# Loading the first rows together, norming the first block alone, and storing the last tile from SyncE

## The diff under test

The loads of all four row blocks of tile 0 are issued one after the other, and SyncE's wait for the first weight unit moves behind them, ahead of the loads that `start_next` issues. The halo's norm runs through all three stages before the pipeline over the other eight blocks begins; the calls of `between` are counted from row block 0. The stores of the last tile's blocks go out from SyncE, with semaphores of their own, and SyncE waits for them at the end.

```diff
-    dsem_names = [...] + [f"x{i}" for i in range(3 * NBLK)] + [f"ost{i}" for i in range(4)]
+    dsem_names = [...] + [f"x{i}" for i in range(3 * NBLK)] + [f"{k}{i}" for i in range(4) for k in ("ost", "last")]
...
-            P.dma("pool", lambda e, hap=hap, r0=r0: e.dma_start(out=out_d.ap()[r0:r0 + 128, :], in_=hap), f"ost{s}",
+            last = t == NT - 1
+            P.dma("sp" if last else "pool", lambda e, hap=hap, r0=r0: e.dma_start(out=out_d.ap()[r0:r0 + 128, :], in_=hap),
+                  f"{'last' if last else 'ost'}{s}",
                   reads=keys, writes=[("out", t, b)])
...
     issued[0] = 1
-    load_rows(hb[0][:, 0, :], 128, 128, hkeys(0, 0))
-    P.raw_wait("sp", "w0", 16)
-    for b in range(1, NBLK):
-        load_rows(hb[0][:, b, :], 128 + b * 128, 128, hkeys(0, b))
+    load_tile(0)
     hold.append(1)
 
     def start_next():
...
         issued[0] = 2
+        P.raw_wait("sp", "w0", 16)
         cload(avec[:], avec_d.ap(), "avec")
...
         def between(i):
             if i == 0:
                 start_next()
-            if i == 4:
+            if i == 3:
                 start_rest()
-            if i > 0:
-                even_v(*blocks[i - 1], view, wk)
-        pipelined(norm_tasks(0, 0, g0) + norm_tasks(1, 0, g0), between)
+            even_v(*blocks[i], view, wk)
+        todo = norm_tasks(0, 0, g0) + norm_tasks(1, 0, g0)
+        for stage in todo.pop(0):
+            stage()
+        pipelined(todo, between)
         even_v(*blocks[-1], view, wk)
...
     finals = [(("d", f"ost{s}"), P.dma_tot.get(f"ost{s}", 0)) for s in range(4)]
+    lasts = [(("d", f"last{s}"), P.dma_tot.get(f"last{s}", 0)) for s in range(4)]
...
-            P.emit("sp", e, esem, dsems)
+            P.emit("sp", e, esem, dsems, final_waits=lasts)
```

More of the change, by code:

```diff
@@ L283, in _build @@
     esem = {e: es.enter_context(nc.semaphore(f"sem_{e}")) for e in ("pe", "act", "dve", "pool")}
-    dsem_names = ["c", "c2", "cc", "ci", "g0", "g1"] + [f"x{i}" for i in range(3 * NBLK)] + [f"ost{i}" for i in range(4)]
+    dsem_names = ["c", "c2", "cc", "ci", "g0", "g1"] + [f"x{i}" for i in range(3 * NBLK)] + [f"{k}{i}" for i in range(4) for k in ("ost", "last")]
     dsem_names += [f"t{i}" for i in range(NHN)]
```

## What the kernel has to compute

```python
def rmsnorm(x, g):
    y = xf * lax.rsqrt(jnp.mean(xf * xf, axis=-1, keepdims=True) + EPS)
    return (y * g.astype(jnp.float32)).astype(x.dtype)
...
    for layer in range(DEPTH):
        hn = rmsnorm(h, norm_mix_g[layer])
        if layer % 2 == 0:
            z = hn @ even_w_in[e]                                   # (B, S, 1536)
            za = jax.nn.gelu(z[..., :2 * A_WIDTH])
            u, v = za[..., :A_WIDTH], za[..., A_WIDTH:]
            zb = z[..., 2 * A_WIDTH:]
            ya = mixer_a(u, v, a_w_s[e], a_b_s[e], a_ln_g[e], a_ln_b[e])
            yb = mixer_b(zb, b_w_pool[e], b_scale[e])
            h = h + jnp.concatenate([ya, yb], axis=-1) @ even_w_out[e]
        else:
            ...
        h = h + swiglu(rmsnorm(h, norm_ffn_g[layer]), ffn_w_gate[layer], ffn_w_up[layer],
                       ffn_w_down[layer])
    return rmsnorm(h, final_norm_g)
```

## Baseline

| | |
|---|---|
| measured time, median of 3 | 2909.41 us (2725.39 to 2972.86) |
| profiled execution, its own time | 2724.2 us |
| span of its slowest core (core 5) | 2722.7 us (the others from 2707.1) |
| TensorE busy | 2613.2 us, 96% |
| VectorE, ScalarE, GpSimd busy | 58%, 26%, 10% |
| mean granted TensorE clock, by core | 0.988 to 0.992 |
| chain that ended last, by engine | PE 84%, DMA 8%, issue 3%, DVE 2% |

### One profiled run, no edit

The page is one execution under the profiler, slowest core; times in us unless marked ns, Lnnn a source line. Parts: engine busy times, 40 slices in busy tenths (PEclk is TensorE's granted clock), DMA queues, the critical chain, the costliest instruction groups (busy, mean ns, idle before and its releaser), DMA issues.

```text
span 2722.7 us, 38706 instructions; the slowest of 8 cores (2707.1 to 2722.7 us)
## 1 busy us (share of the span) xinstructions
PE 2613.2 (96%) x13106; PEld 1241.7 (46%) x13106; DVE 1570.8 (58%) x2362; ACT 717.5 (26%) x1243; POOL 281.9 (10%) x516
## 2 busy tenths in 40 slices
PE   6999889998999999999999999999999999999997
PEld 3584534443444444444444444444444444444443
DVE  5422595771647736586447846387365855479621
ACT  4521113221233231322213222222213222131221
POOL 3101002111011010100101001011001001010000
PEclk9999999998999999999999999999999999999999
DMA  9396889999569865674647446475555646474442
GB/s 199 65 196 148 178 208 200 194 204 235 191 181 217 237 187 196 181 215 167 199 161 232 162 148 217 160 219 174 174 183 192 201 156 208 156 199 139 150 172 87
DMA packets 151728, 496.06 MB, mean 182 GB/s; under 512 B 85200, under 2 KB 85712, under 8 KB 108400
## 3 DMA queue, kind: packets, MB, share of 16 engines
q1 hardware_dynamic: 134544, 393.27, 44.0%
q0 software_dynamic: 16992, 100.33, 20.8%
HBM read 494.26 MB, written 63.96 MB: 205 GB/s over the span
## 4 chain that ended last, share of the span: by engine, by line
PE 84%; DMA 8%; issue 3%; DVE 2%; ACT 1%; POOL 1%; DVEq 0%; SPq 0%; POOLq 0%; ACTq 0%
PE ps L372 84%; DMA sb_wr<-w_units 5%; DMA kept<-sb_wr 2%; DVE sb_acc L911 1%; PE ps L455 1%; DMA sb_wr<-kept 1%; POOL sb_rsd L416 0%; DVE sb_hnt L438 0%; DVE sb_h L777 0%; DMA sb_hA<-sb_hnt 0%; ACT sb_hnt L430 0%; DVE sb_Fall L953 0%; POOL sb_rsd L414 0%; DMA sb_h<-x 0%; DVE sb_Fall L996 0%
## 5 line engine op out<-in xcount | busy, mean ns | idle before, releaser
L372 PE MATMUL ps<-sb_hA,sb_wr 128*128 128x512 bf16 (+1 forms) x4480 | 872.4, 357 | 12.2 <-DMA sb_wr<-w_units 7.8
L372 PE MATMUL ps<-sb_hB,sb_wr 128*128 128x512 bf16 (+2 forms) x3232 | 705.0, 380 | 22.7 <-DMA sb_wr<-w_units 9.8
L911 DVE SCALAR_TENSOR_TENSOR sb_acc<-sb_hc,sb_cw,sb_acc 128x512 f32<-128x512 bf16 x960 | 663.7, 744 | 0.0
L372 PE MATMUL ps<-sb_wr,sb_actT 128*128 128x512 bf16 (+1 forms) x2876 | 637.0, 381 | 9.1 <-DVE sb_actT L804 5.1
L372 PEld LDWEIGHTS ps<-sb_hA,sb_wr 128*128 128x128 bf16 x4480 | 438.2, 98 | 439.8 <-issue 16.2
L372 PEld LDWEIGHTS ps<-sb_hB,sb_wr 128*128 128x128 bf16 x3232 | 314.7, 98 | 406.2 <-issue 42.7
L777 DVE TENSOR_TENSOR sb_h<-ps,sb_h 128x512 f32<-128x512 f32 (+1 forms) x260 | 166.9, 685 | 521.1 <-PE ps L372 520.9
L804 DVE TENSOR_TENSOR sb_actT<-ps,sb_Fall 128x512 bf16<-128x512 f32 (+2 forms) x376 | 246.8, 657 | 364.1 <-PE ps L372 325.5
L802 ACT ACTIVATE sb_Fall<-ps 128x512 f32<-128x512 f32 (+2 forms) x376 | 214.2, 571 | 919.1 <-PE ps L372 652.1
L372 PEld LDWEIGHTS ps<-sb_wr,sb_actT 128*128 128x128 bf16 (+1 forms) x2876 | 279.2, 98 | 355.3 <-issue 29.9
L430 ACT ACTIVATE sb_hnt<-sb_h 128x1024 bf16<-128x1024 f32 x161 | 168.8, 1050 | 368.1 <-DVE sb_h L777 353.6
(11 more groups left out here) (94 smaller groups left out, 929.6 us busy)
## 6 DMA issues: line engine op xcount, KB each, us to landing
sb_wr<-kept SPq DMA_DIRECT2D x232, 1024.0 KB, 6.3
sb_wr<-w_units POOLq DMA_DIRECT2D x67, 1024.0 KB, 17.7
sb_wr<-kept SPq DMA_DIRECT2D x50, 896.0 KB, 5.1
kept<-sb_wr SPq DMA_DIRECT2D x38, 1024.0 KB, 14.6
sb_g<-grow SPq DMA_DIRECT2D x38, 512.0 KB, 9.1
sb_h<-x SPq DMA_DIRECT2D x33, 512.0 KB, 10.7
out<-sb_h POOLq DMA_DIRECT2D x32, 512.0 KB, 4.2
sb_wr<-w_units POOLq DMA_DIRECT2D x14, 896.0 KB, 17.2
```

What stands on the lines that cost most here:

```text
L372: P.pe(lambda e: e.matmul(out, lhsT, rhs, start=start, stop=stop), reads=reads, writes=[("ps", bank)])
L911: P.dve(lambda e: e.scalar_tensor_tensor(out=at, in0=src, scalar=col, in1=at, op0=ALU.mult, op1=ALU.add), reads=[("hc", c), "cw", ("acc", ...
```

## Expected

TensorE, busy 96% between the two ends, left only their idle time to gain. Start 1.5 to 2 us and end 0 to 1 us, summed as 2 to 3 us from 2725.39 us, gave 2723 us; range 2712 to 2940 us.

## On the chip

The edit hardly moved the run time (-0.29%).

Over 22 runs of each, the median was 2726.8 us before and 2718.52 us after. Some executions of either kernel run in a slower state, in which the cores of a die show a lower granted clock; the ratio of the others is 0.9971, with a 95% interval of 0.9961 to 0.9981, which is 7.9 us of 2726.8 us (5.2 to 10.6). The median of 2909.41 us that stands ahead came from three executions, two of which took 7 and 9% longer than the third, and it should not be compared with these.

What follows compares the result with a forecast made beforehand.

Steps and rivals of the forecast that it cites:

- The end: Last store's issue, 0.58 us on GpSimd, should cost somewhat less on SyncE: 0 to 1 us gained.
- The first projection: At the start, first projection matmuls come behind row block 0's transposes, at about 20 us, 2.8 us sooner.
- The start's net: Gain at the start after about 1 us given back in the stretch of the next weights: 1.5 to 2 us.
- later weights: Second weight unit's load sits behind one more norm on GpSimd; about 1 us of the start's gain given back.

## Looking back

### Why the prediction had the direction right and the size wrong

The forecast was 2 to 3 us faster, 2723 us. Measured were 7.9 us (5.2 to 10.6), 2718.52 us. "Within 2%" held. The main cause of the measured gain was put down as the lesser one.

1. **The end, the term that failed.** The prediction gave the last store's move from GpSimd to SyncE 0 to 1 us, by its 0.58 us issue on GpSimd. It was worth 4.96 us: the stretch from the start of the last scale (the last norm's multiplication, on VectorE) to the end of the span fell from 14.31 to 9.35 us, with a spread under 0.12 us over the cores. With the store's move as the only change, the stretch was 9.37 us and the kernel stood at 0.9982 of the time before (0.9970 to 0.9993). This is the main cause of the outcome.

2. **Its mechanism.** The store itself became 0.8 us faster, from the end of the scale to its landing (3.6 to 2.8 us): its issue began 0.08 instead of 0.57 us after the scale, and from issue to landing it took 2.7 instead of 3.0 us. The other 4.2 us lie behind the landing, where GpSimd's closing stands, a time in which no row shows work. Before, it began at the landing; in the changed kernel it could begin with the end of GpSimd's last operation, 4.2 us ahead of the landing (2702.68 and 2706.9 us). In all eight kernels traced, on each of their cores, the span ended 9.4 to 9.7 us after the last thing that GpSimd did or waited for. On the slowest cores it was 9.5 us after the landing that it waited for (kernel before) and 9.5 us after the end of its last operation, in the last norm (changed kernel). With the store issued by GpSimd again and SyncE waiting for it, it was 9.4 us after that issue, and the stretch was 11.87 us. With the store issued by SyncE and GpSimd waiting for it, it was 9.6 us after the landing, and the stretch was 13.62 us. The rival, that a store from GpSimd's queue ends later as such, asked for 14.3 and 9.35 us in these two; another, that only the engine that waits matters, asked for 10.3 us in the first. The prediction priced the store's issue, which ended at 2710.79 us, and did not ask what filled the remaining 11.9 us to the span's end at 2722.7. The Trainium skill, "DMA: Bandwidth & Descriptors", section "Issuing engines are not separate DMA queues", says that starting DMAs on several engines at once saves only the sequencer's time to start them. The traces agree that this time is small: the issue took 0.58 us on GpSimd and 0.33 us on SyncE, which is 0.25 of the 4.96 us. The Trainium skill, "DMA: Bandwidth & Descriptors", section "Specifications", puts the first byte at about 1 us from GpSimd and 0.6 us from SyncE, by estimate 0.4 us less. The 0.3 us between issue and landing lean the same way.

3. **The first projection.** The prediction put it about 2.8 us sooner, right behind the transposes of row block 0, and the first weight unit 1 to 2 us later but still in time. The unit's load took 1.4 us longer, 16.0 instead of 14.6 us from issue to landing. It was in time on six of the eight cores; on the other two the first projection waited 1.2 and 1.9 us for it. In the mean of the cores the projection moved from 23.35 to 19.63 us, 3.7 us sooner.

4. **The start's net.** Forecast were 1.5 to 2 us, after giving back 1 us to later weights. At the first pooling matmul, where the prologue is over, 3.2 us were left (84.86 to 81.65 us), 0.5 us less than at the first projection. Later weights took nothing back: TensorE's waits for them in the first 200 us were 0.6 us in the mean of the cores before and 1.0 us after, and the 0.4 us more is the wait for the first unit in point 3. The second weight unit was issued at 25.1 us, as before (25.4), though behind one more norm, because the rows came early. With the halo's own pass alone and the rows still loaded behind the first unit, that issue slipped to 27.9 us, but no core waited for weights on the way to the pooling matmul. There the norms took the gain back: with the rows late, TensorE waited 6.7 us for them, against 4.4 us in the changed kernel, and the pooling matmul came 0.1 us sooner although the first projection began at 19.19. With the rows together and the halo still in the pipeline it came 1.8 us sooner. So the halo's own pass pays only where the rows come early: it brings the first projection forward, and the rows feed the projections after it.

5. **The sum.** The forecast's own terms, 1.5 to 2 and 0 to 1 us, add up to 1.5 to 3 us and not 2 to 3. Measured, 4.96 + 3.2 = 8.2 us, against 7.9 of the whole. That the start's 3.2 us last to the end is likely, not shown: with the start changed and the stores as before, the ratio was 0.9999 with an interval of 0.9972 to 1.0027. The mean span of the eight cores fell by 2.4 us there (-0.4 to 5.2), and by 3.8 us (1.7 to 5.8) without two executions in which some cores were granted a clock below 0.985. In the four profiled runs with the whole start changed the last scale began at 2697.3 us, and in the two without it at 2701.0 (means of 32 and 16 cores), but single cores of one run lie up to 24 us apart.

6. **The range.** Its upper end rested on the scatter of three runs; over 22 runs the median lay near its lower end.

### What to carry to other kernels

When the chain of waits ends well before the span does, look for the engine that finished last and compare the gap across cores: here it was 9.4 to 9.7 us behind GpSimd in every variant, so the last stores and the wait for them belong to another engine, and both have to move. Putting the issue alone back on GpSimd lost 2.5 us, and the wait alone 4.3 us. When a prologue is reordered, read the gain where the prologue ends: the first matmul moved by 4.2 us in a variant that kept 0.1 us of it.

### What the runs showed of the hardware that was not expected

GpSimd's end costs more than its work. The span ended 9.4 to 9.7 us after its last operation or its last wait, on all cores of eight kernels, while it ended at most 5.5 us after the landing that SyncE waited for in the four that store and wait from SyncE. No row says what happens in that time. Whether GpSimd still sets the end of the changed kernel is open: its last operation, on the path of the last norm, ends 9.5 us before the end, the same time as where it is seen to set it, but a kernel in which it finishes earlier was not tried.
